# Routing logits of the output stage: router's two halves stationary, turned rows moving, sums turned back a tile later

## Chip, cores and metric

The kernel runs on one core of a Trainium2 chip. The metric is the device time of one execution in microseconds, as the median of several runs.

## What is computed

One layer of a hybrid backbone on 2048 noisy tokens and 128 context tokens, D = 1024. The part around the change, per token:

```python
mix = jnp.concatenate([pool, attn], axis=-1) @ w_out
x = x + gate1 * mix
h2 = rms_norm(x, norm2_g) * (1 + scale2) + shift2
...
aff = jax.nn.softmax((xf @ w_router).astype(jnp.float32), axis=-1)
```

`w_router` is 1024 x 16: each token gets 16 affinities. After this each of 16 experts picks its tokens by affinity (16 of the context tokens and 256 of the others), and their SwiGLU results are added to x.

## The kernel before

Four stages follow each other: heads (projections and attention), output, selection, experts. The change lies in the output stage, `stage_output`. It handles 17 tiles of 128 tokens (tile 16 is the context). The tiles 0 to 2 are written out, 3 to 14 are a loop over pairs with values in registers, 15 and 16 are written out again (`run_tiles`). Each engine runs its own `body(t)` in the order of its code, and semaphores join them. In the words below, S(t) is the moment at which the matmuls of tile t begin, and Y(t) the one at which VectorE begins to read their result.

- **PE**, L1997: 48 f32r matmuls of 512 columns (8 pieces of the contraction k, 3 products of high and low parts, 2 halves of the output) give `ps_y`. Behind the products of k = 6, `turn(t - 1)` (L1976) transposes the rows h2 of the tile before in 8 products. At the end of the body, `logits(t - 1)` (L1986) has 8 products in f32: the turned rows `h2T` (128 x 128) stationary, `w_router` (16 columns) moving. The sum `ps_l` has tokens on its partitions.
- **DVE**, L2045: gate (two halves, L2054), adding x (L2058), then `softmax(t - 1)` (L2032), then the mean square (L2064), then h2 in two instructions (L2069, L2072).
- **ACT**, L2095: `copies(t - 1)` moves the turned rows out of PSUM in two halves, `exponentials(t - 1)` is the exponential of the softmax, then the squares of tile t (L2102).
- **POOL** has the power -1/2 only (L2113).
- **SP** issues all DMAs, L1941: `load_cat(t + 1)` brings 1 MB, the attention rows of the next tile, into one of two buffers. It waits until the matmuls of tile t - 1 are done (L1922), but stands in the queue behind `store(t - 1)`, and that waits for h2 of tile t - 1:

```python
sp.dma_start(dst, x1[:, par, :]).then_inc(x1_saved[par], 16)
hold(h2_done, t + 1)
sp.dma_start(g.h2.rearrange("(t p) d -> t p d", p=P)[tile_of(t)].rearrange("o p d -> (o p) d"),
             h2[:, par, :]).then_inc(h2_saved[par], 16)
```

So the load for S(t + 1) leaves after h2(t - 1). At the stage's beginning `w_out` is loaded in 8 pieces, with the first cat tile behind piece 0; ACT and DVE split each piece into a high and a low part.

Of the kernel before, what the change touches and what calls it, by code (L numbers as in the profile page):

```python
# [20 lines left out]
F32 = mybir.dt.float32  # L21
F32R = mybir.dt.float32r
BF16 = mybir.dt.bfloat16
U32 = mybir.dt.uint32
ALU = mybir.AluOpType
# [3 lines left out]
P = 128  # L29
D = 1024  # L30
KD = D // P
# [1818 lines left out]
def stage_output(nc, g, io, outs, held):  # L1850
# [3 lines left out]
    with ExitStack() as ctx:  # L1854
        def sb(name, shape, dt=F32):
            return ctx.enter_context(nc.sbuf_tensor(name, shape, dt))

        def sem(name):
# [10 lines left out]
        h2 = sb("h2", [P, 2, D])  # L1869
        h2T = sb("h2T", [P, KD, P])  # L1870
        junk = sb("junk_o", [P, D])
# [11 lines left out]
        ps_l = ctx.enter_context(nc.psum_tensor("ps_l", [P, 512], F32))  # L1883
        wraw_in, whi, wlo = [sem(f"wo_in{k}") for k in range(KD)], sem("wo_hi"), sem("wo_lo")
        gate_in, rows_in, rows_made = sem("gate_in"), sem("rows_in"), sem("rows_made")
# [4 lines left out]
        scaled, h2_done, h2T_ready, h2T_done, logits_ready = (  # L1890
            sem(n) for n in ("scaled", "h2_done", "h2T_ready", "h2T_done", "logits_ready"))
        lmax_done, nmax_done, lexp_done, lrec_done, aff_done = (
            sem(n) for n in ("lmax_done", "nmax_done", "lexp_done", "lrec_done", "aff_done"))
# [17 lines left out]
        def _(sp):  # L1911
# [45 lines left out]
            for k in range(KD):  # L1957
                sp.dma_start(w_raw[:, k, :], io["w_out"][0, k * P:k * P + P, :]).then_inc(wraw_in[k], 16)
                if k == 0:
                    load_cat(0, 0)  # L1960
# [13 lines left out]
        @block.tensor  # L1974
        def _(pe):
            def turn(t, par):  # L1976

                wait_positive(pe, h2_done, t + 1)
                wait_positive(pe, h2T_done, 2 * t)
                for half in range(2):  # L1980
                    for k in range(4 * half, 4 * half + 4):
                        mm = nc.tensor.transpose(ps_t[:, half, (k % 4) * P:(k % 4) * P + P], h2[:, par, k * P:k * P + P],
                                                 g.ident[:])
                    mm.then_inc(h2T_ready, 1)

            def logits(t, par):  # L1986
                if isinstance(t, int) and t == 0:
                    pe.wait_ge(rows_in, 16 * 4)
                wait_positive(pe, h2T_done, 2 * t + 2)
                wait_positive(pe, lexp_done, t)  # L1990
                wait_positive(pe, lmax_done, t)
                for k in range(KD):
                    mm = nc.tensor.matmul(ps_l[:, 0:NE], h2T[:, k, :], w_router[:, k, :], start=(k == 0),
                                          stop=(k == KD - 1))
                mm.then_inc(logits_ready, 1)

            def body(t, par, prompt, before):  # L1997
                wait_positive(pe, cat_in[par], 16 * before + 16)
                wait_positive(pe, gated, 2 * t - 2)
                for k in range(KD):  # L2000
                    if isinstance(t, int) and t == 0:
                        pe.wait_ge(whi, k + 1)
                        pe.wait_ge(wlo, k + 1)
                    for a, b in ((0, 0), (0, 1), (1, 0)):
                        for half in range(2):
                            mm = nc.tensor.matmul(ps_y[:, par, half, :], cat[:, par, k, a, :],  # L2006
                                                  w[:, b, k, 512 * half:512 * half + 512],
                                                  start=(k == 0 and a + b == 0), stop=(k == KD - 1 and a == 1))
                    if k == 6 and not (isinstance(t, int) and t == 0):
                        turn(t - 1, 1 - par)  # L2010
                mm.then_inc(y_ready, 1)
                if not (isinstance(t, int) and t == 0):
                    logits(t - 1, 1 - par)

            run_tiles(pe, body)
            turn(NT - 1, 0)
            logits(NT - 1, 0)

        @block.vector
        def _(dve):  # L2020
# [5 lines left out]
            def make_rows(b):  # L2026
                dve.wait_ge(gate_in if b else rows_in, 16 * 4)
                nc.vector.scalar_tensor_tensor(rows[:, b, 2, :], rows[:, b, 2, :], 1.0, g2[:], ALU.add,
                                               ALU.mult).then_inc(rows_made, 1)
                dve.wait_ge(rows_made, b + 1)  # L2030

            def softmax(t):  # L2032
# [11 lines left out]

            def body(t, par, prompt, before):  # L2045
                wait_positive(dve, x1_saved[par], 16 * before)
                if isinstance(t, int) and t == 0:
# [11 lines left out]
                if isinstance(t, int) and t == 0:  # L2059
                    make_rows(0)  # L2060
                else:
                    softmax(t - 1)
                wait_positive(dve, ss_done, t + 1)
# [7 lines left out]
                wait_positive(dve, scaled, t + 1)  # L2071
                nc.vector.tensor_tensor(h2[:, par, :], h2[:, par, :], rows[:, prompt, 1, :], ALU.add).then_inc(h2_done, 1)  # L2072

            run_tiles(dve, body)
            softmax(NT - 1)

        @block.scalar
        def _(act):
            for k in range(KD):
                act.wait_ge(wraw_in[k], 16)  # L2080
                nc.scalar.copy(w[:, 0, k, :], w_raw[:, k, :]).then_inc(whi, 1)

            def exponentials(t):
                wait_positive(act, nmax_done, t + 1)
                wait_positive(act, aff_done, t)
                nc.scalar.activation(lexp[:], ps_l[:, 0:NE], ACT.Exp, bias=nmax[:], accum_out=lsum[:]).then_inc(lexp_done, 1)

            def copies(t):
                wait_positive(act, logits_ready, t)
                for half in range(2):  # L2090
                    wait_positive(act, h2T_ready, 2 * t + half + 1)
                    nc.scalar.copy(h2T[:, 4 * half:4 * half + 4, :],
                                   ps_t[:, half, :].rearrange("p (k c) -> p k c", c=P)).then_inc(h2T_done, 1)

            def body(t, par, prompt, before):  # L2095
                if not (isinstance(t, int) and t == 0):
                    copies(t - 1)
                    exponentials(t - 1)
                wait_positive(act, x1_done, t + 1)
                wait_positive(act, ss_done, t)  # L2100
                wait_positive(act, ms_done, t)
                nc.scalar.activation(junk[:], x1[:, par, :], ACT.Square, accum_out=ss[:, par:par + 1]).then_inc(ss_done, 1)  # L2102

            run_tiles(act, body)
            copies(NT - 1)
            exponentials(NT - 1)

# [828 lines left out]
```

## Time and profile before

| what | value |
|---|---|
| runs shown | 3290.72 to 3294.23 us, median 3293.43 us (3 runs) |
| profiled execution | 3294.67 us, of which the span is 3293.0 us |
| PE busy | 3132.0 us, 95% of the span |
| DVE, ACT, POOL busy | 2258.2, 1640.5, 650.2 us |
| output stage | about us 1717 to 1973 of the span |
| in it: `ps_y` matmuls | 816, 197.7 us busy |
| in it: `logits` matmuls | 272 records, 33.2 us busy |

Each f32 product of `logits` shows as two records (272 for 17 tiles of 8), each f32r product as one. Busy times of pipelined matmuls overlap, so what a group takes is read from the distance between the starts of two groups. In a timeline a row is start, duration, engine, line, operation, written tile <- read tiles, shape and count; in brackets stands how long the engine was idle before it and who released it.

### The profile page before, as it was taken

What the parts mean: (1) busy time and instruction counts of PE and PEld (TensorE: products, weight loads), DVE (VectorE), ACT (ScalarE), POOL (GpSimd) and SP (SyncE); (2) the same over time, 40 slices, a digit from 0 to 9 for tenths busy, and PEclk for the clock granted to TensorE, in tenths of its full rate; (3) what the DMA queues carried; (4) which work ended last, traced back from release to release, by engine and by line L of the source; (5) the groups of instructions that cost most, each with busy time, mean ns of one, the idle gap of its engine ahead of it and who ended that gap; (6) DMA issues with size and microseconds to landing.
All of it is one profiled execution on the core that took longest, in us unless ns stands there. A gap on an engine that the chain in (4) does not pass through costs nothing. (4 is left out here: it accounts for less than half of the span.)

```text
span 3293.0 us, 69969 instructions
## 1 busy us (share of the span) xinstructions
PE 3132.0 (95%) x23550; PEld 2953.8 (90%) x23550; DVE 2258.2 (69%) x3849; ACT 1640.5 (50%) x3632; POOL 650.2 (20%) x862
## 2 busy tenths in 40 slices
PE   6999999999999999998979985999999999999998
PEld 4988989989989999997768874999999999999998
DVE  4888888878878888878874447555555555555553
ACT  4556666666656656665652114443443444444442
POOL 2532333333333333331000001000100000000001
PEclk8999999999999999999989997999999999999999
DMA  8654344444344344433326544666666666665663
GB/s 286 239 196 131 120 146 125 127 130 137 118 134 141 121 128 153 127 101 102 112 96 245 192 156 141 192 188 189 199 187 188 190 188 186 189 192 180 191 187 97
DMA packets 373848, 530.69 MB, mean 161 GB/s; under 512 B 29658, under 2 KB 321754, under 8 KB 358490
## 3 DMA queue, kind: packets, MB, share of 16 engines
q1 hardware_dynamic: 363996, 494.52, 46.2%
q0 software_dynamic: 9728, 34.61, 4.6%
q8 instruction: 67, 1.10, 0.1%
q14 instruction: 57, 0.47, 0.0%
HBM read 439.10 MB, written 89.16 MB: 160 GB/s over the span
## 5 line engine op out<-in xcount | busy, mean ns | idle before, releaser
L2610 PE MATMUL ps_gu<-xT,e_w 128*128 128x272 f32 x6144 | 786.2, 290 | 2.1 <-DVE xT L2794 2.1
L2610 PEld LDWEIGHTS ps_gu<-xT,e_w 128*128 128x128 f32 x6144 | 776.8, 188 | 2.5 <-issue 2.3
L2783 DVE TENSOR_TENSOR e_w<-e_raw,e_w 128x2048 fp32r<-128x2048 f32 x190 | 435.3, 2291 | 413.6 <-ACT e_w L2683 413.6
L1082 ACT ACTIVATE e<-ps_s,negm 128x1024 f32<-128x1024 f32 (+2 forms) x416 | 474.3, 1146 | 257.2 <-DVE negm L1472 200.5
L1457 DVE TENSOR_REDUCE mx<-ps_s 128x1 f32<-128x1024 f32 (+3 forms) x428 | 524.4, 1233 | 78.5 <-PE ps_s L745 77.8
L745 PE MATMUL ps_s<-kT,qT 128*128 128x512 f32 (+1 forms) x1920 | 472.7, 385 | 12.6 <-ACT e L1082 11.6
L745 PEld LDWEIGHTS ps_s<-kT,qT 128*128 128x128 f32 x1920 | 341.9, 190 | 88.7 <-ACT e L1082 31.1
L2629 PE MATMUL ps_gu<-hid,e_w 128*128 128x272 f32 x3072 | 412.2, 291 | 0.0
L819 PE MATMUL ps_m<-w,hT 128*128 128x384 f32 x2040 | 391.7, 340 | 3.9 <-DVE o L1524 3.9
L2629 PEld LDWEIGHTS ps_gu<-hid,e_w 128*128 128x128 f32 x3072 | 392.2, 188 | 0.0
L787 PE MATMUL ps_m<-v,aT 128*128 128x128 f32 x2816 | 370.8, 277 | 1.2 <-ACT aT L1068 1.2
L2683 ACT CAST e_w<-e_raw 128x2048 fp32r<-128x2048 f32 x190 | 361.6, 1903 | 1.6
L819 PEld LDWEIGHTS ps_m<-w,hT 128*128 128x128 f32 x2040 | 348.9, 189 | 5.4 <-issue 5.4
L787 PEld LDWEIGHTS ps_m<-v,aT 128*128 128x128 f32 x2816 | 338.5, 192 | 5.2 <-ACT aT L1068 2.8
L1450 DVE SCALAR_TENSOR_TENSOR e<-e,coef 128x512 f32<-128x512 f32 (+1 forms) x480 | 309.9, 693 | 3.4
L1068 ACT COPY aT<-ps_t 128x512 f32<-128x512 f32 (+2 forms) x406 | 214.5, 533 | 169.9 <-PE ps_t L767 165.5
L767 PE MATMUL ps_t<-ident,e 128*128 128x128 f32 x1728 | 256.3, 274 | 10.3 <-DVE e L1450 8.9
L767 PEld LDWEIGHTS ps_t<-ident,e 128*128 128x128 f32 x1728 | 201.0, 141 | 30.2 <-DVE e L1450 17.3
L1326 POOL TENSOR_TENSOR r<-ms,nhalf 128x4 f32<-128x4 f32 x102 | 120.5, 1182 | 480.6 <-ACT ms L1095 480.6
L2006 PE MATMUL ps_y<-wo,cat_o 128*128 128x512 f32 x816 | 197.7, 399 | 11.9 <-DMA cat_o<-cat_d 11.1
L2712 ACT CAST hid<-e_h 128x544 fp32r<-128x544 f32 x64 | 41.4, 646 | 316.4 <-DVE e_h L2826 316.4
L2006 PEld LDWEIGHTS ps_y<-wo,cat_o 128*128 128x128 f32 x816 | 153.1, 191 | 44.2 <-DMA cat_o<-cat_d 11.0
(333 smaller groups left out, 3472.8 us busy)
## 6 DMA issues: line engine op xcount, KB each, us to landing
hT<-hT_d SPq DMA_DIRECT2D x85, 1024.0 KB, 5.3
e_raw<-w_gate SPq DMA_DIRECT2D x64, 1024.0 KB, 5.0
e_raw<-w_up SPq DMA_DIRECT2D x64, 1024.0 KB, 5.0
e_raw<-w_down SPq DMA_DIRECT2D x64, 1024.0 KB, 5.6
tab<-tabs_d SPq DMA_DIRECT2D x85, 256.0 KB, 2.7
hT_d<-hT SPq DMA_DIRECT2D x17, 1024.0 KB, 3.9
cat_o<-cat_d SPq DMA_DIRECT2D x17, 1024.0 KB, 6.0
w_lent<-w_ada SPq DMA_DIRECT2D x16, 1024.0 KB, 5.5
```

The source lines that it names most:

```text
L745: mm = nc.tensor.matmul(ps_s[:, at + x - lo:at + y - lo], lhs, keys, start=(half == 0), stop=(half == 1))
L767: mm = nc.tensor.transpose(ps_t[:, n % 2, m * P:m * P + P], src[:, b * P:b * P + P], g.ident[:])
L787: mm = nc.tensor.matmul(ps_m[:, 0:P], turned[:, m * P:m * P + P], vals, start=(b == 0), stop=(b == last))
L819: mm = nc.tensor.matmul(projected(s), hT[:, s.par, a, k, :], w[:, s.h % 2, b, k, :], start=(k == 0 and a + b == 0), stop=(k == KD - 1 and ...
L1082: nc.scalar.activation(out, src, ACT.Exp, bias=negm[:, s.par, c:c + 1], scale=HD ** -0.5, accum_out=acc).then_inc(exp_done.sem, 1)
L1450: nc.vector.scalar_tensor_tensor(a, b, coef[:], a, ALU.mult, ALU.add).then_inc(mixed.sem, 1)
L1457: nc.vector.tensor_reduce(mx[:, c, n:n + 1], ps_s[:, at:at + hi - lo], AX, ALU.max).then_inc(mx_part.sem, 1)
L2006: mm = nc.tensor.matmul(ps_y[:, par, half, :], cat[:, par, k, a, :], w[:, b, k, 512 * half:512 * half + 512], start=(k == 0 and a + b == 0 ...
L2610: mm = nc.tensor.matmul(ps_gu[:, 2 * (s % 2) + f, 0:SLOTS], w_view(s, a)[:, k, f * P:f * P + P], xT[:, b, k, :], start=(k == 0 and a + b = ...
L2629: mm = nc.tensor.matmul(ps_gu[:, 2 * (d % 2) + f, 0:SLOTS], w_view(s, a)[:, k, f * P:f * P + P], hid[:, b, k, :], start=(k == 0 and a + b ...
L2683: nc.scalar.copy(w[:, s % RING, 0, :], raw[:, s % RAW, :]).then_inc(w_hi, 1)
L2783: nc.vector.tensor_tensor(w[:, s % RING, 1, :], raw[:, s % RAW, :], w[:, s % RING, 0, :].bitcast(F32), ALU.subtract).then_inc(w_lo, 1)
```

## The change

The router's weights are split once into a high and a low part of 16 columns each, side by side in a stationary tile of 128 columns whose other 96 are zero (`make_router`, DVE, tile 0). The turned rows are kept as high part (ACT copy) and low part (`low_turned`, DVE), and both move through the array together, 256 columns. The sum `ps_lT` has experts on its partitions: 32 rows, 256 columns. ACT copies it to SBUF (`copy_logits`), and two small f32 products with `fold_back` turn it back and add the parts (`turn_logits`). `logits` and `turn_logits` of tile t - 2 now stand in the body of tile t, behind k = 1 and k = 3, and nothing stands behind the last matmul of a body. `softmax(t - 1)` moves behind h2(t) on DVE. The 8 pieces of `w_out` share 4 semaphores, and the first cat tile is issued behind piece 1.

```diff
-        h2T = sb("h2T", [P, KD, P])
+        h2T = sb("h2T", [P, KD, 2, P], F32R)
+        router = sb("router", [P, KD, P], F32R)
+        lT = sb("lT", [2 * NE, 2 * P])
+        fold_back = sb("fold_back", [2 * NE, NE])
...
-                sp.dma_start(w_raw[:, k, :], io["w_out"][0, k * P:k * P + P, :]).then_inc(wraw_in[k], 16)
-                if k == 0:
+                sp.dma_start(w_raw[:, k, :], io["w_out"][0, k * P:k * P + P, :]).then_inc(wraw_in[k // 2], 16)
+                if k == 1:
                     load_cat(0, 0)
...
-                wait_positive(pe, h2T_done, 2 * t)
+                wait_positive(pe, h2T_low, 2 * t)
...
-            def logits(t, par):
+            def logits(t):
+
                 if isinstance(t, int) and t == 0:
-                    pe.wait_ge(rows_in, 16 * 4)
-                wait_positive(pe, h2T_done, 2 * t + 2)
+                    pe.wait_ge(router_made, 4)
+                wait_positive(pe, h2T_low, 2 * t + 2)
+                wait_positive(pe, lT_copied, t)
+                for k in range(KD):
+                    mm = nc.tensor.matmul(ps_lT[:, 0:2 * P], router[:, k, :], h2T[:, k].rearrange("p l c -> p (l c)"),
+                                          start=(k == 0), stop=(k == KD - 1))
+                mm.then_inc(lT_ready, 1)
+
+            def turn_logits(t):
+
+                wait_positive(pe, lT_copied, t + 1)
                 wait_positive(pe, lexp_done, t)
                 wait_positive(pe, lmax_done, t)
-                for k in range(KD):
-                    mm = nc.tensor.matmul(ps_l[:, 0:NE], h2T[:, k, :], w_router[:, k, :], start=(k == 0),
-                                          stop=(k == KD - 1))
+                for half in range(2):
+                    mm = nc.tensor.matmul(ps_l[:, 0:NE], lT[:, P * half:P * half + P], fold_back[:], start=(half == 0),
+                                          stop=(half == 1))
                 mm.then_inc(logits_ready, 1)
...
+                    if k == 1 and not (isinstance(t, int) and t < 2):
+                        logits(t - 2)
+                    if k == 3 and not (isinstance(t, int) and t < 2):
+                        turn_logits(t - 2)
                     if k == 6 and not (isinstance(t, int) and t == 0):
                         turn(t - 1, 1 - par)
                 mm.then_inc(y_ready, 1)
-                if not (isinstance(t, int) and t == 0):
-                    logits(t - 1, 1 - par)
 
             run_tiles(pe, body)
+            logits(NT - 2)
+            turn_logits(NT - 2)
             turn(NT - 1, 0)
-            logits(NT - 1, 0)
+            logits(NT - 1)
+            turn_logits(NT - 1)
...
+            def make_router():
+
+                nc.vector.tensor_scalar(router[:, :, 2 * NE:P],
+                                        g.ident[:, 2 * NE:P].rearrange("p (o c) -> p o c", o=1).broadcast_to([P, KD, P - 2 * NE]),
+                                        0.0, None, ALU.mult).then_inc(router_made, 1)
+                nc.vector.tensor_copy(router[:, :, 0:NE], w_router[:]).then_inc(router_made, 1)
+                nc.vector.tensor_tensor(fold_back[:], g.ident[0:2 * NE, 0:NE], g.ident[0:2 * NE, NE:2 * NE],
+                                        ALU.add).then_inc(router_made, 1)
+                dve.wait_ge(router_made, 3)
+                nc.vector.tensor_tensor(router[:, :, NE:2 * NE], w_router[:], router[:, :, 0:NE].bitcast(F32),
+                                        ALU.subtract).then_inc(router_made, 1)
+
+            def low_turned(t):
+
+                wait_positive(dve, lT_ready, t)
+                for half in range(2):
+                    wait_positive(dve, h2T_done, 2 * t + half + 1)
+                    ks = slice(4 * half, 4 * half + 4)
+                    nc.vector.tensor_tensor(h2T[:, ks, 1, :], ps_t[:, half, :].rearrange("p (k c) -> p k c", c=P),
+                                            h2T[:, ks, 0, :].bitcast(F32), ALU.subtract).then_inc(h2T_low, 1)
...
             def body(t, par, prompt, before):
+                if not (isinstance(t, int) and t == 0):
+                    low_turned(t - 1)
                 wait_positive(dve, x1_saved[par], 16 * before)
...
                     make_rows(0)
-                else:
-                    softmax(t - 1)
+                    make_router()
...
                 nc.vector.tensor_tensor(h2[:, par, :], h2[:, par, :], rows[:, prompt, 1, :], ALU.add).then_inc(h2_done, 1)
+                if not (isinstance(t, int) and t == 0):
+                    softmax(t - 1)
 
             run_tiles(dve, body)
+            low_turned(NT - 1)
...
-                act.wait_ge(wraw_in[k], 16)
+                act.wait_ge(wraw_in[k // 2], 32)
...
+            def copy_logits(t):
+
+                wait_positive(act, lT_ready, t + 1)
+                wait_positive(act, logits_ready, t)
+                nc.scalar.copy(lT[:], ps_lT[0:2 * NE, 0:2 * P]).then_inc(lT_copied, 1)
+
             def copies(t):
-                wait_positive(act, logits_ready, t)
+                wait_positive(act, lT_ready, t)
                 for half in range(2):
                     wait_positive(act, h2T_ready, 2 * t + half + 1)
-                    nc.scalar.copy(h2T[:, 4 * half:4 * half + 4, :],
+                    nc.scalar.copy(h2T[:, 4 * half:4 * half + 4, 0, :],
                                    ps_t[:, half, :].rearrange("p (k c) -> p k c", c=P)).then_inc(h2T_done, 1)
 
             def body(t, par, prompt, before):
                 if not (isinstance(t, int) and t == 0):
                     copies(t - 1)
-                    exponentials(t - 1)
                 wait_positive(act, x1_done, t + 1)
                 wait_positive(act, ss_done, t)
                 wait_positive(act, ms_done, t)
                 nc.scalar.activation(junk[:], x1[:, par, :], ACT.Square, accum_out=ss[:, par:par + 1]).then_inc(ss_done, 1)
+                if not (isinstance(t, int) and t == 0):
+                    copy_logits(t - 1)
+                    exponentials(t - 1)
 
             run_tiles(act, body)
             copies(NT - 1)
+            copy_logits(NT - 1)
```

PE, one tile of the loop (the written-out tiles read the same). Before:

```order
L2006 MATMUL ps_y<-wo,cat_o 128x512 x42
L1982 MATMUL o_ps_t<-ident,h 128x128 x8
L2006 MATMUL ps_y<-wo,cat_o 128x512 x6
L1993 MATMUL ps_l<-w_router_sb,h2T 128x16 x8
L2006 MATMUL ps_y<-wo,cat_o 128x512 x42
```

And now, tiles 15 and 16 and what follows them (`ps_lT` is the sum with experts on partitions):

```order
L2021 MATMUL ps_y<-wo,cat_o 128x512 x12
L1998 MATMUL ps_lT<-h2T,router 128x256 x8
L2021 MATMUL ps_y<-wo,cat_o 128x512 x12
L2008 MATMUL ps_l<-fold_back,lT 128x16 x2
L2021 MATMUL ps_y<-wo,cat_o 128x512 x18
L1987 MATMUL o_ps_t<-ident,h 128x128 x8
L2021 MATMUL ps_y<-wo,cat_o 128x512 x18
```

The products for the logits moved from between two bodies into the body, ahead of its last matmuls; the last 18 of one body and the first 12 of the next now stand together.

DVE, written-out tile behind the loop, in the changed kernel:

```order
L2070 TENSOR_TENSOR h2T<-o_ps_t,h2T 128x4x128 [waits h2T_done,lT_ready]
L2070 TENSOR_TENSOR h2T<-o_ps_t,h2T 128x4x128 [waits h2T_done]
L2097 TENSOR_TENSOR x<-ps_y,mod_rows 128x512 [waits y_ready,x1_saved1]
L2097 TENSOR_TENSOR x<-ps_y,mod_rows 128x512
L2101 TENSOR_TENSOR x<-x,x_o 128x1024 [waits gated,xo_in1]
L2106 TENSOR_SCALAR ms_o<-ss_o 128x1 [waits sso_done]
L2111 SCALAR_TENSOR_TENSOR h<-x,rinv_o,mod_rows 128x1024 [waits h2T_ready,h2_saved1,rinvo_done]
L2114 TENSOR_TENSOR h<-h,mod_rows 128x1024 [waits scaled]
L2076 TENSOR_REDUCE lmax<-ps_l 128x1 [waits logits_ready]
```

The two subtractions stand ahead of the gate, and the softmax, which stood between L2058 and L2064, now stands behind h2.

## Rows read from the trace of the kernel before

**Rows 1.** timeline of one steady tile, us: start, duration, engine, operation
```profile
1847.78 1.29 DVE L2054 TENSOR_TENSOR x<-ps_y,mod_rows 128x512 f32<-128x512 f32 x2 [5.71 <-PE ps_y L2006]
1849.11 1.22 DVE L2058 TENSOR_TENSOR x<-x,x_o 128x1024 f32<-128x1024 f32 x1
...
1849.29 9.83 PE L2006 MATMUL ps_y<-wo,cat_o 128*128 128x512 f32 x42
...
1850.90 1.05 ACT L2102 ACTIVATE junk_o<-x 128x1024 f32<-128x1024 f32 x1
...
1856.72 0.36 SPq L1923 DMA_DIRECT2D cat_o<-cat_d  x1
...
1858.73 1.02 PEld L1982 LDWEIGHTS o_ps_t<-ident,h 128*128 128x128 f32 x8
...
1859.59 1.07 ACT L2092 COPY h2T<-o_ps_t 128x512 f32<-128x512 f32 x2 [7.55 <-PE o_ps_t L1982]
...
1860.98 1.98 PEld L1993 LDWEIGHTS ps_l<-w_router_sb,h2T 128*128 128x128 f32 x16
...
1861.40 1.29 DVE L2054 TENSOR_TENSOR x<-ps_y,mod_rows 128x512 f32<-128x512 f32 x2 [5.80 <-PE ps_y L2006]
...
1862.90 7.33 PE L2006 MATMUL ps_y<-wo,cat_o 128*128 128x512 f32 x31
```

**Rows 2.** timeline of PE alone, output stage
```profile
1753.59 9.81 PE L2006 MATMUL ps_y<-wo,cat_o 128*128 128x512 f32 x42 [1.35 <-DMA cat_o<-cat_d]
...
1876.92 9.83 PE L2006 MATMUL ps_y<-wo,cat_o 128*128 128x512 f32 x42 [0.25 <-DMA cat_o<-cat_d]
...
1945.11 9.83 PE L2006 MATMUL ps_y<-wo,cat_o 128*128 128x512 f32 x42
```

**Rows 3.** timeline of the DMA queue SPq, same stretch
```profile
1747.06 0.43 SPq L1923 DMA_DIRECT2D cat_o<-cat_d  x1
...
1870.09 0.35 SPq L1923 DMA_DIRECT2D cat_o<-cat_d  x1
```

**Rows 4.** waits, us 1760 to 1945: total us, times, longest
```profile
PE ps_y L2006 <- DMA cat_o<-cat_d: 0.5, 2, 0.2
```

**Rows 5.** DMA view, us 1790 to 1940; last number: us from issue to landing
```profile
cat_o<-cat_d SPq DMA_DIRECT2D x11, 1024.0 KB, 5.8
```

**Rows 6.** DMA view, us 1870.0 to 1870.3 alone
```profile
cat_o<-cat_d SPq DMA_DIRECT2D x1, 1024.0 KB, 6.7
```

**Rows 7.** timeline of PE, first stage, f32r products of 256 columns
```profile
127.03 3.22 PE L908 MATMUL ps_s<-w,hT 128*128 128x256 f32 x24
130.08 4.33 PE L819 MATMUL ps_s<-w,hT 128*128 128x384 f32 x24
```

**Rows 8.** timeline of the first two tiles
```profile
1723.17 2.93 PE L2006 MATMUL ps_y<-wo,cat_o 128*128 128x512 f32 x6 [9.27 <-DMA cat_o<-cat_d]
...
1724.39 1.05 ACT L2081 CAST wo<-wo_raw 128x1024 fp32r<-128x1024 f32 x1 [2.98 <-DMA wo_raw<-w_out]
...
1743.28 0.15 DVE L2064 TENSOR_SCALAR ms_o<-ss_o 128x1 f32<-128x1 f32 x1
```

**Rows 9.** groups by form, whole kernel: line, operation, count | busy, mean ns
```profile
L1655 DVE TENSOR_TENSOR w<-w_raw,w 128x256 fp32r<-128x256 f32 x24 | 8.2, 419 | 0.0
```

**Rows 10.** timeline of the last tile
```profile
1965.06 1.97 PE L1982 MATMUL o_ps_t<-ident,h 128*128 128x128 f32 x8 [6.19 <-DVE h L2072]
...
1967.71 3.60 PE L1993 MATMUL ps_l<-w_router_sb,h2T 128*128 128x16 f32 x16 [0.67 <-ACT h2T L2092]
1971.34 0.17 DVE L2035 TENSOR_REDUCE lmax<-ps_l 128x1 f32<-128x16 f32 x1 [6.33 <-PE ps_l L1993]
```

**Rows 11.** timeline of PE near the end of the first stage
```profile
1487.70 2.54 PE L745 MATMUL ps_s<-kT,qT 128*128 128x512 f32 x7 [1.95 <-ACT e L1082]
```

**Rows 12.** stretches: length, busy of PE, PEld, DVE, ACT, POOL, granted clock, DMA share, GB/s
```profile
1489.00:1492.40 3.40, 2.85 (x10) 2.13 (x9) 2.88 (x5) 0.89 (x6) 1.49 (x3) 0.51 0.20 54
...
1750.00:1753.60 3.60, 2.25 (x20) 2.07 (x18) 2.75 (x5) 0.08 (x1) 0.00 (x0) 1.00 0.99 354
```

More of the change, by code:

```diff
@@ L1883, in stage_output @@
         ps_l = ctx.enter_context(nc.psum_tensor("ps_l", [P, 512], F32))
-        wraw_in, whi, wlo = [sem(f"wo_in{k}") for k in range(KD)], sem("wo_hi"), sem("wo_lo")
+        ps_lT = ctx.enter_context(nc.psum_tensor("ps_lT", [P, 512], F32))
+        wraw_in, whi, wlo = [sem(f"wo_in{k}") for k in range(KD // 2)], sem("wo_hi"), sem("wo_lo")
         gate_in, rows_in, rows_made = sem("gate_in"), sem("rows_in"), sem("rows_made")
@@ L1891, in stage_output @@
             sem(n) for n in ("scaled", "h2_done", "h2T_ready", "h2T_done", "logits_ready"))
+        h2T_low, lT_ready, lT_copied, router_made = (sem(n) for n in ("h2T_low", "lT_ready", "lT_copied", "router_made"))
         lmax_done, nmax_done, lexp_done, lrec_done, aff_done = (
```

## Prediction

> **What bounds the kernel now.** The change lies in the output stage, 250 of 3293 us, so I read that stage and not the shares of the whole: first the timeline of one steady tile, then PE's and the DMA queue's own timelines over all tiles, then the waits.
>
> In [rows 1] PE takes 13.61 us from body to body (1849.29 to 1862.90) without a gap. Of these the logits take 1.92 us (weight loads from 1860.98, next body at 1862.90). That looks like a stage bound by PE, in which each microsecond taken from PE is won. But the same rows show a second chain, which runs over two tiles. Y (VectorE starts on the sums) is at 1847.78; h2 of that tile and its store go ahead of the next cat load in SP's queue, so that load is issued only at 1856.72, 8.94 us behind Y. It feeds the body at 1862.90.
>
> [Rows 2 to 6] tell how near that chain is. At the beginning the load issued at 1747.06 came late: the body at 1753.59 had waited 1.35 us. Later the load issued at 1870.09 took 6.7 us, and the body at 1876.92 waited again. Between 1760 and 1945 there are two such waits of 0.2 us, and the median load lands after 5.8 us. So a median load is ready some 0.3 us early, and one of 6.7 us is late. Two resources are about even: PE with 2 x 13.61 = 27.2 us for two tiles, and the chain with
>
> 12.11 (S to Y, 1849.29 to 1861.40) + 8.94 (Y to issue) + 5.8 (landing) + 0.1 (landing to first matmul: 1870.09 + 6.7 = 1876.8 against 1876.92) = 26.95 us.
>
> **The change, part by part.**
>
> *PE.* Removed: 1.92 us of f32 products per tile, which stood behind Y. Added inside the body: 8 f32r products of 256 columns and 2 f32 products of 16 columns. The trace has f32r products of 256 columns with 128-column weights: 24 of them in 130.08 - 127.03 = 3.05 us, 0.127 each [rows 7], so 1.02 us. The f32 products of 16 columns come as two records each, 1.92 / 16 = 0.12 us a record [rows 1], so 4 x 0.12 = 0.48 us. Together **L = 1.50 us**. Bounds: 1.3 us, if a 256-column product takes half of a 512-column one (42 of these from 1849.29 to 1858.73, 0.225 each, so 0.11) and a small record 0.1; 1.6 us if each change of shape costs a few hundredths more. PE alone would need 13.61 - 1.92 + 1.50 = 13.2 us per tile, 0.4 less.
>
> The Trainium skill (FP8 and Floating Point Precision, TensorE Precision Notes) says that true FP32 takes four passes through the array. This trace shows two records per f32 product and 0.12 us a record; by the page the two small products would be 8 passes and L would be 1.98 us. That is a rival below.
>
> *The cat chain.* The new products move from behind Y to ahead of it: S to Y grows from 12.11 to 13.61 us, while the freed time behind Y makes the next body want its load 1.9 us sooner. Y to the issue changes by two small terms. The softmax leaves the way to h2: the squares now start at 1850.90 though x1 ended at 1849.11 + 1.22 = 1850.33 [rows 1]; with the loop's register waits left in I take 0.4 us of these 0.57. Against it, the two subtractions of `low_turned` stand ahead of the gate. The copies start at 1859.59 and end at 1860.66; a subtraction of 512 columns out of PSUM costs what a gate half does (two in 1.29), so the second ends near 1861.6, where Y is 1861.40 now: 0.2 us later. Net 0.2 earlier (between 0.5 earlier and 0.1 later). Two tiles now need
>
> 13.61 + 8.94 - 0.2 + 5.8 + 0.1 = **28.25 us**, against 26.4 us that PE needs.
>
> The stage is then bound by the load: 14.1 us per tile, 0.9 us of wait in each on average. The two chains (even and odd tiles) run side by side, so single waits go from nothing to some 2.5 us. From S(2) = 1753.59 to S(16) = 1945.11 are 191.5 us [rows 2]; seven times 28.25 are 197.75 us: **+6.2 us**. A landing 0.3 us off changes this by 2 us, the net term's bounds by -2.1 and +2.1, those of L by -1.6 and +0.8.
>
> *The first tiles.* `make_router` stands ahead of the mean square of tile 0, which is at 1743.28 [rows 8]; the squares are ready by then, so all of it delays h2(0), the load of the third tile, and S(2), which waited for that load already [rows 2, 3]. 768 columns of zeros at 1.22 us for 1024 (L2058, [rows 1]) are 0.9 or, at a faster rate, 0.5 us; three small operations cost between 0.15 (the mean square itself) and 0.42 us (256 columns, [rows 9]). I take 0.8 + 0.6 = **+1.4 us** (0.95 to 2.2). The weights: S(0) was 1723.17, piece 1 was there at 1724.39 and held the matmuls up again. Now both pieces come ahead of cat, so S(0) comes 1.2 us later, but k = 1 follows k = 0 at once; the pairs hold the split of piece 2 back to about the time when PE is through with the first two pieces. I take 0, with 1.7 us to either side, since PE is at half clock here (6 matmuls in 2.93) and the granted clock may rise elsewhere.
>
> *The end.* Body 16 contains its own L, which nothing behind it gives back: **+1.5 us**. The softmax leaves the chain to h2(16) and the subtractions enter: **-0.3 us**. Behind the last transposes (1965.06, [rows 10]) come one more subtraction (0.7), 8 products at half clock (16 records took 3.6 us, 0.22 each: 1.8 and 0.3 for the last to end), ACT's copy of 32 x 256 (0.4, between 0.2 and the 0.54 of a 512-column half in [rows 1]), 4 records (1.2 with their end): 4.4 us where now 3.6 us stand between 1967.71 and 1971.34: **+0.8 us**.
>
> The rest costs nothing: `copy_logits` and `exponentials` find ACT idle (it waits 7.55 us for PE in each tile, [rows 1]), the softmax behind h2 fills VectorE's wait for PE, 5.8 us. If that cover went, the copies of the next tile would be late first; it is 3 us wide.
>
> **Sum.** 6.2 + 1.4 + 1.5 - 0.3 + 0.8 = +9.6 us on 3294.67 us, that is 3304.3 us for the profiled execution. The median of the runs shown is 1.24 us lower, so I forecast **3303.0 us**. What a measurement can tell from no change is 0.2%, 6.6 us. With the bounds added as if half of them fell together, this case reaches from 3298 to 3309 us.
>
> **The rivals.**
> - *The load keeps up* (not slower). It decides if the chain falls under 26.4 us, 1.85 us less than I count; the landing would have to be 4 us, where [rows 5, 6] have 5.8 and 6.7. Then PE's saving counts: 14 x 0.4 = -5.8, + 1.4 + 1.5 - 0.3 + 0.8 = -2.4 us, 3291 us; with L = 1.3 another -3.0 us, 3288 us, and a little less in the products of the loop would pass 0.2%. For it speaks that the load shares its engines with the store of h2 just ahead, which could overlap otherwise; against it that the order and distance of the three transfers do not change. Chance 0.10.
> - *The load is priced lower.* With a landing of 4.4 us two tiles need 26.85 us: 7 x 26.85 = 188.0, -3.5 us, and with the other terms -0.1: 3293.3 us, no change. The Trainium skill (DMA: Bandwidth & Descriptors, Anatomy of one DMA) gives 2.0 us and bytes / 436e3 for one DMA from GpSimd, which is 4.4 us for 1 MB; the traced loads, from SP and with other transfers at their side, do not agree. Chance 0.08.
> - *The clock falls in a wait.* A wait of 1.35 us left the granted clock at 1.00, one of 1.95 us was followed by 0.51 for 3.4 us [rows 11, 12]. My chain has single waits up to 2.5 us. At half clock PE does half the work, 1.7 us lost each time; two to four such falls give 3306 to 3310 us. Chance 0.14.
> - *Four passes* for the small products: L = 1.98 adds 0.48 x 8 = 3.8 and some at the end: 3307 us. Chance 0.03.
> - My forecast: 0.65.
>
> **How the numbers follow.** Of my own case a quarter lies under +6.6 us (landings a little shorter, a larger net term). Slower: 0.65 x 0.75 + 0.14 + 0.03 = 0.66. Faster by over 0.2% is only the better half of the first rival: 0.05. The rest, 0.29, is no change. The range 3292 to 3311 us takes in the second rival and nearly all of the clock falls; outside it lie the first rival and the far tail.
>
> **What would show it.** Right: L2021 waits for cat_o in most bodies, 10 to 14 us in total where it was 0.5 us; S(t) to S(t + 2) near 28.2 us; L1998 at 0.127 us each; the load issued 8.7 us behind Y and still landing after some 5.8 us; S(2) 1.4 us later. Wrong: a body distance of 13.2 us without waits (first rival), a granted clock under 1.00 in the loop (third), or waits of PE on `copy_logits` or h2, which I count as hidden.

## The result and the profile after

| | before | after |
|---|---|---|
| median of 6 runs each, us | 3292.93 | 3304.75 |
| lowest and highest, us | 3290.72, 3297.70 | 3302.66, 3309.72 |
| profiled execution (span), us | 3294.67 (3293.0) | 3302.66 (3301.0) |
| output stage, first `w_out` load issued to first expert load issued, us | 255.83 | 266.49 |

The ratio is 1.0038, with a 95% interval from 1.0025 to 1.0051: slower, by 11.8 us in the medians. The output stage of the profiled execution is 10.7 us longer. The stage ahead of it, which the change does not touch, ended 2.1 us sooner in this one execution (first `w_out` load at 1714.90 against 1717.01), and the rest of the program took 0.6 us less: hence a span that is only 8.0 us longer. I use the stage below. In it body 2 is the first that waits for its load and then runs slow; by Y the stage lost 4.9 us up to Y(2), 4.2 us from Y(2) to Y(15), and 1.5 us behind that. As in the prediction, S(t) is the first matmul of body t, Y(t) the moment when VectorE starts on its sums.

First the timeline of the changed kernel around body 9, the counterpart of [rows 1]; start and duration in us.

```profile
1852.31 1.28 DVE L2097 TENSOR_TENSOR x<-ps_y,mod_rows 128x512 f32<-128x512 f32 x2
...
1852.88 3.01 PE L2021 MATMUL ps_y<-wo,cat_o 128*128 128x512 f32 x12 [0.63 <-DMA cat_o<-cat_d]
...
1855.73 1.11 PE L1998 MATMUL ps_lT<-h2T,router 128*128 128x256 f32 x8
...
1859.52 0.52 PEld L2008 LDWEIGHTS ps_l<-fold_back,lT 32*128 32x128 f32 x4 [0.35 <-issue]
1859.52 0.61 PE L2008 MATMUL ps_l<-fold_back,lT 32*128 32x16 f32 x4
...
1865.53 1.29 DVE L2070 TENSOR_TENSOR h2T<-o_ps_t,h2T 128x512 fp32r<-128x512 f32 x2 [4.02 <-ACT h2T L2143]
1866.74 1.28 DVE L2097 TENSOR_TENSOR x<-ps_y,mod_rows 128x512 f32<-128x512 f32 x2
1868.05 1.22 DVE L2101 TENSOR_TENSOR x<-x,x_o 128x1024 f32<-128x1024 f32 x1
...
1869.44 1.06 ACT L2152 ACTIVATE junk_o<-x 128x1024 f32<-128x1024 f32 x1 [3.45 <-DVE x L2101]
```

Then the DMA queue SPq a little later, and PE's own timeline over the stage.

```profile
1874.31 0.35 SPq L1943 DMA_DIRECT2D h_d<-h  x1
1874.92 0.35 SPq L1928 DMA_DIRECT2D cat_o<-cat_d  x1
```

```profile
1752.96 4.61 PE L2021 MATMUL ps_y<-wo,cat_o 128*128 128x512 f32 x12 [3.89 <-DMA cat_o<-cat_d]
...
1783.36 3.00 PE L2021 MATMUL ps_y<-wo,cat_o 128*128 128x512 f32 x12 [1.47 <-DMA cat_o<-cat_d]
...
1824.93 3.01 PE L2021 MATMUL ps_y<-wo,cat_o 128*128 128x512 f32 x12 [0.54 <-DMA cat_o<-cat_d]
...
1880.45 3.00 PE L2021 MATMUL ps_y<-wo,cat_o 128*128 128x512 f32 x12 [0.24 <-DMA cat_o<-cat_d]
...
1936.67 3.04 PE L2021 MATMUL ps_y<-wo,cat_o 128*128 128x512 f32 x12 [0.76 <-DMA cat_o<-cat_d]
```

Read them as one chain: body 9 starts at 1852.88; its sums are there at 1866.74, 13.86 us later ([rows 1]: 12.11); the load that body 11 needs is issued at 1874.92, 8.18 behind Y, just after the store of h2 at 1874.31; body 11 starts at 1880.45, 5.53 behind the issue, and had waited. 13.86 + 8.18 + 5.53 = 27.57 us for two tiles. From S(7) = 1824.93 to S(15) = 1936.67 four such pairs took 111.74 us, 27.94 each, where PE without a wait needs 2 x 13.52 (`ps_lT` of one body at 1855.73, of the next at 1869.25).

The waits of us 1765 to 1950 (total, times, longest) and the DMA view of 1790 to 1950 (last number: median us from issue to landing) answer to [rows 4, 5].

```profile
PEld ps_l L2008 <- issue: 4.6, 13, 0.4
...
PE ps_y L2021 <- DMA cat_o<-cat_d: 3.6, 5, 1.5
```

```profile
cat_o<-cat_d SPq DMA_DIRECT2D x12, 1024.0 KB, 5.7
```

The wait for `cat_o` is 3.6 us where it was 0.5, the landing is what it was. To the 3.6 us one must add the 0.73 us ahead of body 13, which the view puts to VectorE: its load was issued at 1902.48, took 5.86 us, and the body started at 1908.49. The first row is one that I had not thought of: 13 times PE's loader stands idle for 0.35 us ahead of the small products.

The end of the stage, against [rows 10]:

```profile
1963.22 1.29 DVE L2070 TENSOR_TENSOR h2T<-o_ps_t,h2T 128x512 fp32r<-128x512 f32 x2 [4.21 <-ACT h2T L2143]
1964.42 1.22 DVE L2048 SCALAR_TENSOR_TENSOR mod_rows<-mod_rows,g 128x1024 f32<-128x1024 f32 x1
...
1965.67 1.29 DVE L2097 TENSOR_TENSOR x<-ps_y,mod_rows 128x512 f32<-128x512 f32 x2
...
1976.29 2.08 PE L1998 MATMUL ps_lT<-h2T,router 128*128 128x256 f32 x8 [1.40 <-DVE h2T L2070]
...
1979.89 0.17 DVE L2076 TENSOR_REDUCE lmax<-ps_l 128x1 f32<-128x16 f32 x1 [3.65 <-PE ps_l L2008]
```

L2048 is `make_rows(1)`, the row scale of the prompt's tile. It now stands behind the subtractions of tile 15 (`low_turned`) and ahead of the gate of the last tile, which starts only when it is through. In the kernel before it fell into a wait of VectorE.

### The profile page after: what moved, and what is told of

The parts are those of the page before. It is cut to its first block and busy times, and to the rows that moved or that the text cites. A ratio compares the mean times of both kernels' runs of the same rounds, so it can differ in the third digit from the quotient of the medians.

```text
span 3301.0 us, 69953 instructions
## 1 busy us (share of the span) xinstructions
PE 3131.2 (95%) x23482; PEld 2945.5 (89%) x23482; DVE 2280.0 (69%) x3887; ACT 1646.7 (50%) x3649; POOL 650.8 (20%) x862
```

## The experiments

Twelve kernels ran, in three sets of four; each set shares a chip and its runs of the kernel before. "Over before" is the difference of the medians in one set. "Body" is the usual distance from Y to Y; where bodies wait, both kinds are given. "Stage" is taken as in the table above, from the profiled execution.

| kernel | median, us | over before | ratio, 95% interval | stage | body |
|---|---|---|---|---|---|
| e1_early | 3292.67 | -3.0 | 0.9992 (0.9982 to 1.0001) | 254.70 | 13.55 |
| e2_before_early | 3291.97 | -3.7 | 0.9988 (0.9979 to 0.9997) | 253.15 | 13.62 |
| e3_back | 3306.34 | +10.6 | 1.0027 (1.0016 to 1.0038) | 266.55 | 13.97 |
| e4_wide | 3306.67 | +11.0 | 1.0031 (1.0019 to 1.0042) | 267.48 | 13.3, 14.6 to 15.1 |
| e5_once | 3306.94 | +11.2 | 1.0032 (1.0020 to 1.0044) | 268.44 | 13.6 to 14.6 |
| e10_early_wide | 3289.44 | -6.3 | 0.9981 (0.9972 to 0.9990) | 251.17 | 13.29 |
| e8_back_early | 3300.44 | +4.7 | 1.0015 (1.0006 to 1.0024) | 260.57 | 13.97 |
| e7_all | 3287.57 | -8.2 | 0.9976 (0.9966 to 0.9985) | 248.06 | 13.29 |
| e9_changed_again | 3310.15 | +14.1 | 1.0042 (1.0028 to 1.0055) | 269.17 | 13.52, 14.3 to 15.2 |
| e11_before_early | 3291.95 | -4.1 | 0.9987 (0.9978 to 0.9996) | 252.69 | 13.58 |
| e12_all_late | 3303.14 | +7.1 | 1.0024 (1.0015 to 1.0033) | 263.31 | 13.3, 14.6 to 14.8 |
| e13_all_again | 3286.86 | -9.2 | 0.9971 (0.9960 to 0.9982) | 249.76 | 13.29 |

My theory going in: the load of `cat_o`, queued behind the store of h2, sets the pace, and L in the body has lengthened its chain. The rivals: PE's own work has grown, the subtractions hold VectorE up, or the first and last tiles carry the loss.

**e1_early: the load leaves its place behind the h2 store.** The buffer is free once the matmuls of its tile are done, which is just ahead of Y, so the load may be issued right behind the store of x1. Only the order of SP's issues changes.

```diff
                 sp.dma_start(dst, x1[:, par, :]).then_inc(x1_saved[par], 16)
+                if not (isinstance(t, int) and t > NT - 3):
+                    load_cat(t + 2, par)
                 hold(h2_done, t + 1)
...
-                    load_cat(t + 1, 1 - par)
                     load_x(t + 1, 1 - par, 0)
```

> The changed kernel, with the load of the cat tile t + 2 issued right behind the store of x1 of tile t, ahead of the wait for h2(t). Theory (the load chain sets the pace): no body waits for cat_o any more, bodies follow at the 13.5 us that PE takes, S(2) to S(16) falls from 197.2 to 189-190 us, S(2) comes 3 to 4 us earlier; 11 to 12 us less than the changed kernel, about the time of the kernel before. Rival (only PE's own new work costs time, the waits are hidden anyway): within 2 us of the changed kernel.

Measured: 3 us under before, where the changed kernel is 12 to 14 us over it. In the timeline of e1 (DMA queue and VectorE) the load is issued 3.38 us behind Y:

```profile
1857.65 1.28 DVE L2097 TENSOR_TENSOR x<-ps_y,mod_rows 128x512 f32<-128x512 f32 x2
...
1860.42 0.34 SPq L1941 DMA_DIRECT2D y_sample<-x  x1
1861.03 0.34 SPq L1928 DMA_DIRECT2D cat_o<-cat_d  x1
```

No body but the first waits for `cat_o` any more, S(2) included, and the bodies are 13.55 or 13.56 us apart, one like the other, though single loads still land after 5.3 to 5.8 us in the loop. With this, and with the same edit on the kernel before (next), the load chain is shown to be where nearly all of the loss sat. The stage is 11.8 us shorter than in the changed kernel: 5.6 us of it ahead of Y(2), 5.9 us from there to Y(15). It also says that PE's own body is 13.55 us, not the 13.2 that I had counted.

**e2_before_early and e11_before_early: the same edit on the kernel before** (its diff is the same, in the older lines). It gives what the change is worth once the load is out of the way.

> The kernel before, with the same early load. Theory: it was only just short of the load chain, so it gains little: the wait of 1.35 us at S(2) and some 1.0 us of waits in the loop, 2 to 3 us less than before, bodies 13.6 us apart. Rival (an early load helps any version alike): as much as in the changed kernel, 10 us.

> The kernel before with the early load, again. Expected 3 to 4 us under the kernel before; S to S 13.62 us without a wait in the loop.

Measured: -3.7 and -4.1 us; bodies of 13.62 and 13.58 us. So the kernel before loses some 4 us to the same queue order: 1.35 in the one wait at S(2) [rows 2], 0.5 in the loop [rows 4]; the rest I could not separate from the scatter of the first tiles. Set beside e1: 3292.67 against 3291.97 in the same set. With no load in the way, the change as it stands is worth nothing: 13.55 us a body against 13.62, 0.07 saved, and the last body (S to Y 15.13 us against 12.19) takes more than all of that back; the stage is 1.5 us longer, the median 0.7.

**e3_back and e8_back_early: the 256-column products go back behind the last matmul**, once with the late load and once with the early one.

```diff
-                    if k == 1 and not (isinstance(t, int) and t < 2):
-                        logits(t - 2)
...
                 mm.then_inc(y_ready, 1)
+                if not (isinstance(t, int) and t == 0):
+                    logits(t - 1)
 
             run_tiles(pe, body)
-            logits(NT - 2)
```

> The changed kernel, with the 8 products of logits(t - 1) back behind the last matmul of body t; turn_logits stays behind k = 3. Theory: the way from S to Y is 1.0 us shorter while PE's work is the same, the load chain needs about 26.9 us for two tiles, as much as PE: 3 to 7 us less than the changed kernel, waits for cat_o nearly gone, perhaps 0.3 us of wait for the low parts in each tile instead. Rival (the amount of PE's work alone counts, not its place): no change against the changed kernel.

> Early load, and the 8 products of logits(t - 1) back behind the last matmul of body t. With the load chain gone PE alone decides: bodies stay at the 13.97 us that the same place gave with the late load, since PE waits for the low parts there, so 5 to 6 us more than with the early load alone. If these bodies also fall to 13.55 us, the load chain had still been in them.

e3 shortens S to Y, and as the theory asks the waits for `cat_o` in the loop are gone. But the 3 to 7 us that I had expected did not come, a miss: another wait has come, in which PE stands in front of the low parts. The waits of e3, us 1765 to 1945 (total, times, longest):

```profile
PEld ps_lT L1998 <- DVE h2T L2069: 8.0, 13, 0.7
...
PE ps_lT L1998 <- DVE h2T L2069: 2.5, 13, 0.3
```

Its bodies are 13.97 us with the late load and 13.97 with the early one, so this is PE's pace: 0.42 us a body worse than e1, 15 bodies, 6.3 of the 7.7 us by which e8 is over e1 (both taken over before). The placing inside the body is thus right in itself, and wrong only for a load whose issue hangs on Y.

The two runs also show what the late load costs where no body of the loop waits for it. Of the 6.0 us by which e3's stage is longer than e8's, 5.7 lie ahead of Y(2): its load came late (wait of 3.04 us at S(2)), and behind the wait PE ran at half clock, 0.50 in the window from 1755.4 to 1759.4, so that S(2) to Y(2) took 15.76 us where 12.8 is usual in this kernel.

**e4_wide and e10_early_wide: 128 rows instead of 32 in the small products.** The copy takes all of `ps_lT` (rows 32 to 127 of it are zeros, from the router's zero columns), and `fold_back` gets zero rows.

```diff
-        lT = sb("lT", [2 * NE, 2 * P])
-        fold_back = sb("fold_back", [2 * NE, NE])
+        lT = sb("lT", [P, 2 * P])
+        fold_back = sb("fold_back", [P, NE])
...
-                nc.vector.tensor_tensor(fold_back[:], g.ident[0:2 * NE, 0:NE], g.ident[0:2 * NE, NE:2 * NE],
+                nc.vector.tensor_tensor(fold_back[:], g.ident[:, 0:NE], g.ident[:, NE:2 * NE],
...
-                nc.scalar.copy(lT[:], ps_lT[0:2 * NE, 0:2 * P]).then_inc(lT_copied, 1)
+                nc.scalar.copy(lT[:], ps_lT[:, 0:2 * P]).then_inc(lT_copied, 1)
```

> The changed kernel, with lT, its copy and fold_back on 128 partitions (96 of them zero), so that the two small products load weights of 128 rows. Theory: the 0.35 us in which the weight load stands idle ahead of the small products comes from the change from 128 to 32 rows; it goes, each body is 0.26 us shorter, the whole 3 to 4 us faster. Rival (every change of shape costs this): no change.

> Early load and 128-row small products together. With the load chain out of the way the theory expects that the 0.23 us that the wide products took off each body now count: bodies 13.3 us apart (13.55 with the early load alone), 3 to 4 us less than with the early load alone. If the gain fails again, the 0.35 us of idle weight load was hidden behind the matmuls in flight and the bodies stay at 13.55 us.

Timeline of e10, PE and its loader, around the small products:

```profile
1847.64 2.60 PEld L2021 LDWEIGHTS ps_y<-wo,cat_o 128*128 128x128 f32 x12
...
1850.28 0.64 PEld L2008 LDWEIGHTS ps_l<-fold_back,lT 128*128 128x128 f32 x4
1850.51 0.51 PE L2008 MATMUL ps_l<-fold_back,lT 128*128 128x16 f32 x4
1850.84 3.99 PEld L2021 LDWEIGHTS ps_y<-wo,cat_o 128*128 128x128 f32 x18
```

The loader goes from one to the next without the 0.35 us, and the body falls from 13.55 to 13.29. 15 x 0.26 = 3.9 us; e10 stands 3.3 us lower than e1, both taken over before. With the late load nothing of it can be seen. The waits of e4, us 1765 to 1945:

```profile
PE ps_y L2021 <- DMA cat_o<-cat_d: 4.5, 5, 1.5
```

e4 shows both kinds of body, 13.29 without a wait and up to 15.08 with one: what PE saved it spends on waiting. S to Y is 0.26 us shorter here too, which by the chain alone should have given 0.26 us a pair, 1.8 us over the loop; the loads landed later in this execution (6.2 us in the mean against 5.8). Over before it was +11.0 us, with the changed kernel at +11.8 and +14.1 in other sets, so a small gain is not excluded; it can't be told from the scatter of the landings.

**e5_once: work of VectorE out of the two busy places.** `make_router` goes behind h2(0), `make_rows(1)` ahead of `low_turned(15)`.

```diff
             def body(t, par, prompt, before):
+                if isinstance(t, int) and t == NS:
+                    make_rows(1)
                 if not (isinstance(t, int) and t == 0):
                     low_turned(t - 1)
...
                     make_rows(0)
-                    make_router()
...
-                if not (isinstance(t, int) and t == 0):
+                if isinstance(t, int) and t == 0:
+                    make_router()
+                else:
                     softmax(t - 1)
```

> The changed kernel without its two one-time costs: make_router behind h2(0) instead of ahead of its mean square, make_rows(1) ahead of the subtractions of tile 15 instead of behind them. Theory: S(2) comes 1.0 us earlier and Y(16) 1.2 to 1.4 us earlier, 2 to 3 us less than the changed kernel, 4 us if the shorter wait at S(2) also keeps the clock up; the loop is unchanged. Rival (both lie beside waits that end later anyway): no change.

A miss, and inconclusive: +11.2 us. In the profiled execution the third load was issued 1.0 us sooner than in the changed kernel, as expected (31.0 us behind the first `w_out` load against 32.0), but took 6.7 us to land and not 6.0, and body 2 waited 4.06 us and ran at half clock for longer. The last body took 14.96 us although VectorE was free, since it waited for its own load. Both gains are smaller than the scatter of the landings, so a single kernel with a late load does not show them.

**e7_all and e13_all_again: early load, 128 rows and both moves together.** e13 is the same kernel again, in another set.

> Early load, wide small products, and both one-time costs moved away. Theory: gains add, since only PE is left: 3.5 us (wide) and 1.3 us (rows of tile 16) less than with the early load alone, nothing from the router's place (h2(0) is not waited for in that version, except 0.2 us); 7 to 9 us less than the kernel before.

> The same with the early load. Expected 7 to 9 us under the kernel before, and 3 to 5 us under the kernel before with the early load: 15 bodies of 13.29 instead of 13.62 us, less 0.8 us for the longer way behind the last transposes.

-8.2 and -9.2 us. Here the value of the second move shows: Y(15) to Y(16) is 13.32 us in both and 14.54 in e10. The timeline of e7 has the scale in a wait again, ahead of the subtractions:

```profile
1944.06 1.22 DVE L2048 SCALAR_TENSOR_TENSOR mod_rows<-mod_rows,g 128x1024 f32<-128x1024 f32 x1
...
1947.93 1.29 DVE L2070 TENSOR_TENSOR h2T<-o_ps_t,h2T 128x512 fp32r<-128x512 f32 x2 [2.66 <-ACT h2T L2144]
1949.14 1.28 DVE L2097 TENSOR_TENSOR x<-ps_y,mod_rows 128x512 f32<-128x512 f32 x2
```

This is the version that beats the kernel before and the kernel before with the early load. Against the latter (e11, same set) the repaired change is worth 5.1 us; the highest of its runs is 3289.95 us, the lowest of e11's 3290.46.

**e12_all_late and e9_changed_again: the load put back.** e12 is e13 with the load behind the h2 store again and nothing else; e9 is the changed kernel beside it.

> The changed kernel with wide small products and both one-time costs moved, but with the load in its old place behind the store of h2. Theory: without the early load nothing of PE's saving comes through, and two bodies take 27.5 to 28 us though PE needs 26.6; 7 to 11 us over the kernel before. Rival (the gains are of their own and add): 5 us less than the changed kernel, which would be 5 us over the kernel before.

> The changed kernel once more, so that it shares chip and hours with the three others of this set. Expected: 10 to 12 us over the kernel before, as in the first measurement.

e12 is 7.1 us over before, e13 9.2 under it: 16.3 us for the place of one issue in a queue. e12's bodies mostly alternate between 13.3 and up to 14.95, about 28.0 us for two tiles, though PE would need 26.6. So the load's place decides. But the rival that I had written down for e12, that the gains add, is not dead: e12 is 7.0 us under e9 in the same set and 4.7 under the first result of the changed kernel, taken over before, where the rival had asked for 5. Part of PE's and VectorE's savings does come through a late load. e9 came out at +14.1 where I had put 10 to 12. Its profiled stage is 2.7 us longer than that of the first profile of the same kernel: 1.2 up to Y(2) (S(2) 0.4 us later, after a wait of 4.63 us; then S(2) to Y(2) 16.39 us and not 15.58, with more of the body at half clock), 0.8 in the loop, 0.7 in the last body. By the stages e9 is 5.9 us over e12: 1.2 in the loop (Y(2) to Y(15)), 1.6 in the last body, 2.8 in the first tiles (the load of body 2 left 1.3 us sooner behind Y(0), and PE ran at half clock for 3.4 us and not 6.8), the rest ahead of Y(0).

## Why the prediction was right, and where its sizes were off

The sign and the mechanism came out as forecast: the stage is bound by the load chain, and moving L ahead of Y costs more than it saves. Term by term, in the profiled stage:

| term | forecast | measured |
|---|---|---|
| first tiles, S(2) | +1.4 | +1.5 (start of stage to S(2): 36.58, then 38.06) |
| loop, S(2) to S(16) | +6.2 | +5.9 (191.5, then 197.4) |
| last body, S(16) to Y(16) | +1.5 | +3.1 (12.18, then 15.3) |
| Y(16) to its transposes | -0.3 | -0.5 (7.77, then 7.25) |
| transposes to `lmax` | +0.8 | +0.7 (6.28, then 6.97) |
| sum | +9.6 | +10.7 |

That the sum is so near is in part luck. L, the clock and the last body came out dearer than counted, the way from Y to the issue cheaper, and even the +1.5 us at S(2) is made of other parts than I had: Y(0) 0.5 us later, the router's weights 1.0, the row vectors 0.5, and a landing 0.5 us shorter (5.97 us against 6.49).

- *L.* I counted 1.50 us and it was 1.85: without a wait a body is 13.52 to 13.55 us, and without the old logits 13.61 - 1.92 = 11.7 remained. The eight wide products took 1.05 and the four records 0.54, nearly as priced (1.02 and 0.48); the missing 0.26 is the loader's pause before a 32-row load, which e10 takes away. I had bounded L at 1.6 by "a few hundredths a change of shape"; the bound was too narrow, since no row of before had a load of fewer than 128 rows in such a place.
- *The chain.* Forecast 13.61 + 8.94 - 0.2 + 5.8 + 0.1 = 28.25, measured 27.94: S to Y 13.86 (L), Y to issue 8.2 instead of 8.7. Two things made that difference. The squares start 0.17 us behind x1 where it was 0.57, and the subtractions cost nothing: VectorE is busy with them right up to Y, but Y stands 0.44 us behind the start of the last matmul, where it stood 0.43 us before. And I had taken 8.94, which was the value of the even tiles; the chain that decides runs over the odd ones, with 8.69 before and 8.18 to 8.21 now. The landing was right, 5.7. Seven times 27.94 are 195.6, so the chain itself cost 4.1 us, not 6.2.
- *The clock*, my third rival, came true once, at S(2), and filled most of the gap of 1.9 us between this and the loop's 5.9. The windows view (length, busy of PE, PEld, DVE, ACT, POOL, granted clock, DMA share, GB/s):

```profile
1749.00:1753.00 4.00, 0.11 (x2) 0.04 (x1) 2.68 (x5) 1.15 (x2) 0.00 (x0) 1.00 0.97 379
1753.00:1757.00 4.00, 4.00 (x11) 3.14 (x12) 2.60 (x3) 0.00 (x0) 0.55 (x1) 0.57 1.02 339
1757.00:1760.00 3.00, 3.00 (x19) 2.62 (x18) 0.00 (x0) 0.36 (x1) 0.00 (x0) 1.00 1.04 418
```

  PE had waited 3.89 us, and the first 12 matmuls then took 4.61 us where 12 take 3.0. That is 1.6 us. The granted clock, 0.57 over these 4 us and 0.51 over their first 3.4, was at its lower level (1.2 GHz) for some 3.4 us and then back at 1.00 (2.4 GHz). I had allowed for single waits of 2.5 us at most. But my own terms gave more: 1.35 us of wait at S(2) before, 1.4 us of delay, and 1.9 us of logits that no longer stand ahead of it. The later waits, of 1.5 us and less, left the clock at 1.00. (For the wait of 1.35 us at S(2) before, the row in [rows 12] ends together with the wait; the clock from 1753.6 to 1760 was 1.00 as well.)
- *The last body.* I had put in L and missed `make_rows(1)`, which the subtractions pushed out of a wait and onto the way to Y(16): 1.2 us, shown by e10 against e7. I had counted what is added ahead of the gate, and not what stood between it and the gate already.
- *The waits of PE on `cat_o`.* I had asked for 10 to 14 us in most bodies. The row shows 3.6 us in the loop, with body 13's wait it is 4.4, and 8.3 with S(2). From body 7 on only every second one waits (7, 9, 11, 13, 15), since the two chains run side by side and the even one, started later, finds its load there (landings of 4.8 or 4.9 us for bodies 6, 8, 10, 12; why these were shorter than the odd ones' 5.4 to 6.1 is open). And a row's wait is shorter than what the pair of tiles loses, since it starts only when the queued matmuls are through: by distance the loop lost 27.94 - 27.04 = 0.9 us a pair.
- *The router's making* took 1.02 us by its rows (1742.16 to 1743.18), where I had 1.4; the row vectors on which the step ahead of it waits landed 0.5 us later. The weights' new order I had put at nothing. It wasn't tried by itself, and Y(0) lies anywhere from 19.9 to 22.5 us behind the first load over all versions, so that stays open.
- *Four passes*, the small rival: the records are two for each f32 product, 4 records in 0.54 us. The Trainium skill's four passes (FP8 and Floating Point Precision, TensorE Precision Notes) don't agree with this count. The price is refuted; how many passes stand behind one record no run here shows.
- *The load keeps up* and *the load is priced lower*: refuted by the landings, 5.7 us. Why the median is 11.8 us over before when the profiled stage is 10.7 over it, I read from the spread of the landings: the profiled execution was the fastest of six, and its loads in the loop were among the shortest of the late-load versions (mean over bodies 2 to 16 5.8 us, against 6.1 to 6.3 in e3, e4, e5, e9 and e12). In four of those five the half clock at S(2) also lasted longer, 6.8 us and not 3.4. The other five executions of the changed kernel have no trace, so this is argued and not shown.

## What to carry to other kernels

Before pricing work that moves inside a loop body, follow what is issued *behind* that body's result: here a 1 MB load stood in one queue behind a store that waited for the normalised rows, so that each us put ahead of the sums came back as waiting, and the 1.9 us saved behind them bought nothing. Where two resources are within 0.3 us of each other, look first for what can be issued sooner (here the load could go 5 us sooner, 3.3 us behind Y instead of 8.2); only after that do savings of the busy engine count. Add up a wait from all its terms (old wait, delay, removed work ahead of it) before judging whether the clock survives it, and look at rare work, such as a scale made once, wherever a new step is put in front of it.

## What was unexpected of the hardware

- A weight load of 32 rows behind 128-row matmuls stood idle 0.35 us, 15 times in the stage (5.3 us in total by the waits view), while all 128-row loads run on beside the matmuls. Filling the rows up with zeros took the pause away and made the body 0.26 us shorter, though it quadruples what is loaded. The edit widens the moving tile `fold_back` as well, so which of the two rids the loader of the pause is not separated, and the cause inside the engine is open. The Trainium skill (TensorE: Matmul & The Clock Gate, Part 3, The mechanism) says in one sentence that a weight load overlaps running matmuls only where its row group differs, and in another that it also does so where it goes to the background weight buffer. Only the second agrees with this trace, where loads of the same 128 rows overlap all along; that the load with fewer rows is the one that stands, neither sentence says.
- The same 1 MB load lands after very different times: body 3's took 7.2 to 9.3 us in every version, with other transfers beside it (401 GB/s in all from 1757 to 1764 of the changed kernel, where 1 MB in 7 us is 150), those of the loop 4.8 to 7.4. With the late issue such differences go straight into the time; with the early one the bodies were alike to 0.01 us.
- Around the waits of 3.0 to 4.6 us at S(2) the granted clock went to its lower level (1.2 GHz) in all six kernels that had one, for 3.4 us in the changed kernel and e12, and for 6.8 us in e3, e4, e5 and e9; after PE's wait of 1.47 us at S(4), and the shorter ones, it stayed at 1.00.
